# The last gate panel of a three-layer block, split into two halves of the tokens

## The chip, the cores and the metric

One core of a Trainium2 chip runs the whole kernel. The metric is the device time of one execution in microseconds. TensorE (PE) multiplies, VectorE (DVE), ScalarE (ACT) and GpSimd (POOL) work element by element, SyncE (SP) issues the transfers.

## What is computed

Two layers of one network (a gated linear recurrence and a dilated window attention, each with a gated feed-forward block) and then a third, hybrid layer, for 512 tokens of width 1024 in fp32. Only the end of the third layer matters here:

```python
def rmsnorm_2(x, g):
    y = x * lax.rsqrt(jnp.mean(x * x, axis=-1, keepdims=True) + EPS)
    return y * g

    gate = jax.nn.sigmoid(rmsnorm_2(x, g_ple) @ w_ple_gate)
    x = x + gate * (p_i @ w_ple)
    return x
# and over the whole: rmsnorm_2(x, g_final)
```

`w_ple_gate` is 1024 x 1024, `w_ple` 256 x 1024.

## The kernel before

Everything is held transposed: channels on the 128 partitions, in 8 groups `j`, tokens (512) along the free dimension. `h` is the stream of 8 such tiles. Weights come in panels of 128 x 2048 fp32 (1 MB). Each fp32 product is made of three fp32r products: ACT copies the panel to a rounded `w_hi`, POOL makes the rest `w_lo = raw - w_hi`, and the inputs are split in the same way into `u_hi` and `u_lo`. A panel of 8 x 256 channels so takes 48 matmuls of 512 columns: for two output groups (`c` = 0, 1), 8 times `w_hi` by `u_hi` and `w_hi` by `u_lo`, and then 8 times `w_lo` by `u_hi` (`panel`, L1571). Two PSUM banks take a panel's two outputs, and the next panel uses the other two (`pair`). All order is by semaphores and by the order in which each engine's queue is written.

The last stage is the panels `gate` to `gate + 3`. For each panel q, DVE multiplies both banks by the norm's factor `rstd` (L1536), ACT takes the sigmoid in place, DVE multiplies by `side` (the product `p @ w_ple`, made before, L1521) and adds to `h` (L1522), ACT squares `h` into `sq8`, DVE adds the squares into `ssq` and multiplies `h` by the final gain (L1525). In the last panel the first output (`c` = 0) is announced by `last_half` ahead of the second, and its two squares are not added on DVE: `norm(7)` sums over the channels with a matrix of ones by three fp32 matmuls, one of `ssq` and two of `sq8`, into the bank `MS`. An fp32 matmul is issued as two passes.

ACT then takes `rstd = exp(-0.5 * ln(mean + eps))` in two steps that need two tables, with the load of the first written ahead of the last two squares (L1029); the factor is written back to `MS` for DVE and once more to `rstd` for POOL. DVE multiplies six of the eight tiles by it (L1560), POOL the other two (L617), and SP stores the output in six transfers of one or two tiles (L526), each a row of 2 KB a partition and tile, as the products come out.

Of the kernel before, what the change touches and what calls it, by code (L numbers as in the profile page):

```python
# [10 lines left out]
ALU = mybir.AluOpType  # L11
# [3 lines left out]
P = 128  # L15
S = 512
DM = 1024
# [132 lines left out]
def build(nc, wall, x_t, p_t, vecs_d, ident_d, cs_d, lmask_d, amask_d, sel_d, out_t):  # L150
    with ExitStack() as ctx:
# [216 lines left out]
        gate_done = sem("gate_done")  # L368
        side_done = sem("side_done")
        gained = sem("gained")  # L370
        last_half = sem("last_half")
        rstd_out = sem("rstd_out")
        out_ready = sem("out_ready")
        out_ready_pool = sem("out_ready_pool")
# [87 lines left out]
        def by_four(t):  # L462

            return t.rearrange("p (a r) -> p r a", r=TT)

        def rx_banks(t):

            return [PB[n] for n in ((0, 1), (2, 3), (6, 7), (4, 5))[t]]
# [5 lines left out]
        def _(sp):  # L474
# [41 lines left out]
            for p in range(PAN["ple"], PAN["end"]):  # L516
# [2 lines left out]
                sp.dma_start(raw[:, p % 2, :], wall[at]).then_inc(raw_loaded[p % 2], 16)  # L519
            out_v = out_t.rearrange("(k p) s -> p k s", p=P)  # L520

            stores = ((out_ready, 0, 2), (out_ready_pool, 6, 7), (out_ready, 2, 4), (out_ready_pool, 7, 8),
                      (out_ready, 4, 5), (out_ready, 5, 6))
            for ready, a, b in stores:
                sp.wait_ge(ready, b - (OUT_SPLIT if a >= OUT_SPLIT else 0))
                sp.dma_start(out_v[:, a:b, :], h[:, a:b, :]).then_inc(out_stored, 16)  # L526
            sp.wait_ge(out_stored, 16 * len(stores))


# [1 line left out]
        def _(pool):  # L531
# [79 lines left out]
                        fold_keys(p, l)  # L611
            lo_panels(HOUT + 1, PAN["end"])

            pool.wait_ge(gained, KC)
            pool.wait_ge(rstd_out, 1)
            for j in range(OUT_SPLIT, KC):
                nc.gpsimd.tensor_tensor(h[:, j, :], h[:, j, :], rstd[:], ALU.mult).then_inc(out_ready_pool, 1)  # L617

# [1 line left out]
        def _(act):  # L622
# [395 lines left out]
                ins.then_inc(group_free, 1)  # L1018
            conv(PAN["gate"] + 1)
            norm_scale(6)  # L1020
            for q in range(4):
                if q < 2:
                    conv(PAN["gate"] + q + 2)
                for c in range(2):
                    j = 2 * q + c
                    act.wait_ge(pin_ready, j + 1)
                    af(sgate[:, j, :], sgate[:, j, :], ACT.Sigmoid).then_inc(sgate_ready, 1)
                if q == 3:
                    nc.scalar.preload_act_table(ACT.Ln)  # L1029
                for j in (2 * q, 2 * q + 1):  # L1030
                    act.wait_ge(h_ready, KC * 7 + j + 1)
                    squares(7, j)
            act.wait_ge(ms_ready, 8)
            ch.link(af(rstd[:], MS[:], ACT.Ln, bias=eps[:, 0:1], scale=1.0 / DM))
            af(MS[:], rstd[:], ACT.Exp, scale=-0.5).then_inc(rstd_ready, 1)
            act.wait_ge(rstd_ready, 8)
            af(rstd[:], rstd[:], ACT.Exp, scale=-0.5).then_inc(rstd_out, 1)


        @block.vector  # L1040
        def _(dve):
# [473 lines left out]
            residual(PAN["rg_out"], GRP["rg_out"], 1, 5, 5)  # L1515
            ffn(2, 6, 5)

            def gated(j):

                dve.wait_ge(sgate_ready, j + 1)  # L1520
                ch.link(tt(sgate[:, j, :], sgate[:, j, :], side[:, j, :], ALU.mult))  # L1521
                tt(h[:, j, :], h[:, j, :], sgate[:, j, :], ALU.add).then_inc(h_ready, 1)  # L1522

            def last_gain(j):
                ts(h[:, j, :], h[:, j, :], vec(GAIN[7], j), None, ALU.mult).then_inc(gained, 1)  # L1525

            dve.wait_ge(rstd_ready, 7)
            for q in range(4):
                g = GRP["gate"] + q
                for c in range(2):  # L1530
                    j = 2 * q + c
                    if q == 3 and c == 0:
                        dve.wait_ge(last_half, 1)
                    else:
                        dve.wait_ge(panel_done, PAN["gate"] + q + 1)
                    tt(sgate[:, j, :], pair(g)[c][:], rstd[:], ALU.mult).then_inc(pin_ready, 1)  # L1536
                dve.wait_ge(pin_ready, 2 * q + 2)
                if q == 0:
                    dve.wait_ge(group_free, GRP["gate"] + 2)
                dve.sem_inc(group_free, 1)  # L1540
                for j in (2 * q, 2 * q + 1):
                    gated(j)
                if q == 3:
                    break
                for j in (2 * q, 2 * q + 1):
                    dve.wait_ge(sq_ready, SQ0[7] + j + 1)
                    if j == 0:
                        ins = cp(ssq[:], sq8[:, j, :])
                    else:
                        dve.wait_ge(sum_added, SQ0[7] + j)  # L1550
                        ins = tt(ssq[:], ssq[:], sq8[:, j, :], ALU.add)
                    ins.then_inc(sum_added, 1)
                    last_gain(j)
            for j in (KC - 2, KC - 1):
                dve.wait_ge(sq_ready, SQ0[7] + j + 1)
                last_gain(j)
            dve.wait_ge(gained, KC)
            dve.wait_ge(rstd_ready, 8)
            for j in range(OUT_SPLIT):
                tt(h[:, j, :], h[:, j, :], MS[:], ALU.mult).then_inc(out_ready, 1)  # L1560


        @block.tensor
        def _(pe):
# [4 lines left out]
                return c if i is None else i * step + c  # L1569

            def panel(p, g, x_hi, x_lo, i=None, pstep=2, gstep=2, ks=tuple(range(KC)), first=True, last=True,  # L1571
                      inputs=None, m=None, banks=None, norm_at=None, half_done=None):

# [17 lines left out]
                for c in range(2):  # L1593
                    for n, k in enumerate(ks):
                        ins = mm(banks[c][:], w[1][:, n, c * P:(c + 1) * P], x_hi[:, k, :], False,
                                 last and n == nk - 1)
                    if c == 0 and half_done is not None:
                        ins.then_inc(half_done, 1)
                ins.then_inc(panel_done, 1)

            def first_panel():
# [66 lines left out]

            def norm(m):

                if m == 7:
                    pe.wait_ge(sum_added, SQ0[m] + KC - 2)
                    mm(MS[:], ones[:], ssq[:], True, False)
                    for j in (KC - 2, KC - 1):
                        pe.wait_ge(sq_ready, SQ0[m] + j + 1)
                        ins = mm(MS[:], ones[:], sq8[:, j, :], False, j == KC - 1)
                    ins.then_inc(ms_ready, 1)
                    return
                pe.wait_ge(sum_added, SQ0[m] + (2 * KC if m == TWIN else KC))
                ins = mm(MS[:], ones[:], ssq[:])  # L1680
                if m == TWIN:
                    ins = mm(PB[5][:], ones[:], ssq2[:])
                if m in (0, 2):
                    for t in range(TT):
                        ins = mm(PB[5][:, t:t + 1], near(ssq, t), ones[:, 0:1])
                if m == 2:
                    for t in range(TT):
                        ins = mm(PB[5][:, TT + t:TT + t + 1], far(ssq, t), ones[:, 0:1])
                ins.then_inc(ms_ready, 1)

            def near(t, n):
                return t[:, n * P:(n + 1) * P]
# [309 lines left out]
            norm(6)  # L2002
            panel(PAN["gate"], GRP["gate"], u_hi, u_lo, inputs=(u_ready, KC * 6))
            for q in range(1, 4):
                panel(PAN["gate"] + q, GRP["gate"] + q, u_hi, u_lo, half_done=last_half if q == 3 else None)
            norm(7)


# [100 lines left out]
```

## Time and profile before

| | |
|---|---|
| Time, median of 3 runs (lowest to highest) | 2210.27 us (2207.42 to 2211.67) |
| Time of the profiled execution | 2211.5 us |
| Its span, from the first to the last instruction | 2209.7 us |
| Mean granted TensorE clock | 0.99 |
| PE busy | 2167.8 us, 98% |
| POOL, DVE, ACT busy | 51%, 46%, 34% |
| DMA | 203.15 MB, 92 GB/s over the span |

Times inside the execution are counted in us from the span's start. A matmul's busy time holds its way through the array too, so the distance from start to start tells what a further one costs. The idle time of an engine is listed with what ended it.

### The profile page before, as it was taken

To read this page: it belongs to the slowest core of one execution; us is meant where nothing else is said; L and a number is where in the kernel's file an instruction comes from. 1 tells how busy PE (TensorE), PEld (TensorE's weight loads), DVE (VectorE), ACT (ScalarE), POOL (GpSimd) and SP (SyncE) were. 2 spreads that over 40 slices of the span, in tenths; PEclk is the share of its full clock that TensorE was granted. 3 is DMA by queue.
4 is the path that set the end of the run, shared out by engine and by line. 5 is a ranking of instruction groups with operands and counts; after the bars stand their busy time and mean duration, and the time that the engine had idled before them with its cause. 6 is when DMAs were issued, how large, how long until landed. Compare 5 with 4: busy or idle time off the path is not lost.

```text
span 2209.7 us, 25588 instructions
## 1 busy us (share of the span) xinstructions
PE 2167.8 (98%) x9910; PEld 1805.0 (82%) x9910; DVE 1013.6 (46%) x1150; ACT 743.9 (34%) x843; POOL 1124.8 (51%) x811
## 2 busy tenths in 40 slices
PE   9999989999999999999999999999999999999997
PEld 8888868888888888978888888887888788888885
DVE  6365645444322344353555523553478445553225
ACT  5234343222222445453222223523443332222233
POOL 5455426555555433336555555544566455555452
PEclk9999999999999999999999999999999999999998
DMA  4221103222223221213222232222222222222321
GB/s 173 75 76 44 53 23 111 95 95 97 108 99 111 89 80 74 77 58 134 95 95 95 95 109 100 96 96 94 95 95 95 95 96 95 95 95 105 114 95 57
DMA packets 30501, 203.15 MB, mean 92 GB/s; under 512 B 3300, under 2 KB 3556, under 8 KB 6632
## 3 DMA queue, kind: packets, MB, share of 16 engines
q1 hardware_dynamic: 30440, 202.29, 25.8%
q8 instruction: 44, 0.72, 0.1%
q14 instruction: 17, 0.14, 0.0%
HBM read 200.18 MB, written 2.10 MB: 92 GB/s over the span
## 4 chain that ended last, share of the span: by engine, by line
PE 95%; ACT 2%; DVE 2%; issue 1%; DVEq 0%; POOL 0%; ACTq 0%; POOLq 0%
PE bank L1566 94%; ACT L626 1%; ACT w_hi L626 0%; ACT rstd L626 0%; DVE forget L1157 0%; PE bank L1846 0%; DVE un L1228 0%; DVE un L1231 0%; DVE q_dec L1188 0%; DVE h L1560 0%; ACT u_hi L626 0%; PE bank L1867 0%; DVE scores L1207 0%; ACT sq L626 0%; DVE o_hi L1232 0%
## 5 line engine op out<-in xcount | busy, mean ns | idle before, releaser
L537 POOL TENSOR_TENSOR w_lo<-raw,w_hi 128x512 fp32r<-128x512 f32 x680 | 977.4, 1468 | 921.0 <-ACT w_hi L626 921.0
L1566 PE MATMUL bank<-u_hi,w_hi 128*128 128x512 f32 x1952 | 769.2, 394 | 0.8 <-PE bank L1566 0.8
L1566 PE MATMUL bank<-u_lo,w_hi 128*128 128x512 f32 x1952 | 761.2, 390 | 0.0
L626 ACT ACTIVATE w_hi<-raw 128x2048 fp32r<-128x2048 f32 (+1 forms) x189 | 358.8, 1899 | 968.2 <-PE bank L1566 962.5
L1566 PE MATMUL bank<-u_hi,w_lo 128*128 128x512 f32 x1952 | 487.3, 389 | 0.0
L1566 PEld LDWEIGHTS bank<-u_hi,w_hi 128*128 128x128 f32 x1952 | 367.5, 188 | 79.4 <-issue 4.2
L1566 PEld LDWEIGHTS bank<-u_lo,w_hi 128*128 128x128 f32 x1952 | 367.5, 188 | 77.7 <-issue 2.6
L1566 PEld LDWEIGHTS bank<-u_hi,w_lo 128*128 128x128 f32 x1952 | 366.6, 188 | 76.5
L1566 PE MATMUL bank<-act_hi,w_hi 128*128 128x512 f32 x528 | 205.4, 389 | 0.0
L1566 PE MATMUL bank<-act_lo,w_hi 128*128 128x512 f32 x528 | 205.4, 389 | 0.0
L1070 DVE TENSOR_TENSOR h<-h,bank 128x512 f32<-128x512 f32 x48 | 30.8, 684 | 309.9 <-PE bank L1566 309.9
L1092 DVE TENSOR_TENSOR sq<-bank,rstd 128x512 f32<-128x512 f32 x66 | 45.7, 692 | 269.0 <-PE bank L1566 236.8
L1566 PE MATMUL bank<-act_hi,w_lo 128*128 128x512 f32 x528 | 125.5, 389 | 0.0
L1096 DVE TENSOR_TENSOR un<-un,sq 128x512 f32<-128x512 f32 x66 | 88.0, 1334 | 76.0 <-ACT sq L626 76.0
L1566 PEld LDWEIGHTS bank<-act_lo,w_hi 128*128 128x128 f32 x528 | 99.1, 188 | 20.6
L1566 PEld LDWEIGHTS bank<-act_hi,w_lo 128*128 128x128 f32 x528 | 99.1, 188 | 20.6
L1566 PEld LDWEIGHTS bank<-act_hi,w_hi 128*128 128x128 f32 x528 | 99.1, 188 | 20.5
L556 POOL TENSOR_TENSOR w_lo<-raw,w_hi 128x512 fp32r<-128x512 f32 x64 | 91.2, 1450 | 37.5 <-ACT w_hi L626 29.4
L1098 DVE TENSOR_TENSOR act_lo<-un,act_hi 128x512 f32 x66 | 101.0, 1530 | 8.1
L1061 DVE TENSOR_TENSOR ssq<-ssq,sq 128x512 f32<-128x512 f32 x56 | 81.0, 1447 | 30.4 <-ACT sq L626 26.4
L626 ACT ACTIVATE u_hi<-h,vecs 128x512 fp32r<-128x512 f32 x56 | 37.6, 719 | 162.0 <-DVE h L1070 160.4
L1097 DVE CAST act_hi<-un 128x512 f32 x66 | 82.3, 1247 | 9.7 <-DVE un L1096 3.7
(252 smaller groups left out, 2167.2 us busy)
## 6 DMA issues: line engine op xcount, KB each, us to landing
raw<-wall SPq DMA_DIRECT2D x186, 1024.0 KB, 4.8
h<-x_t SPq DMA_DIRECT2D x3, 512.0 KB, 8.4
out_t<-h SPq DMA_DIRECT2D x2, 512.0 KB, 3.3
out_t<-h SPq DMA_DIRECT2D x4, 256.0 KB, 3.4
raw<-wall SPq DMA_DIRECT2D x2, 256.0 KB, 4.6
h<-x_t SPq DMA_DIRECT2D x2, 256.0 KB, 3.9
raw<-wall SPq DMA_DIRECT2D x1, 512.0 KB, 7.6
lmask_f<-lmask_in SPq DMA_DIRECT2D x1, 512.0 KB
```

Source lines behind the costliest of these rows:

```text
L537: ins = nc.gpsimd.tensor_tensor(w_lo[:, s, c], raw[:, s, c], w_hi[:, s, c].bitcast(F32), ALU.subtract)
L556: ins = nc.gpsimd.tensor_tensor(w_lo[:, s, c], raw[:, s, c], w_hi[:, s, c].bitcast(F32), ALU.subtract)
L626: return nc.scalar.activation(out, in_, func, **k)
L1061: ins = tt(total[:], total[:], sq[:, n % 2, :], ALU.add)
L1070: tt(h[:, j, :], h[:, j, :], pair(g0 + q)[c][:], ALU.add).then_inc(h_ready, 1)
L1092: tt(sq[:, s, :], pair(g)[0][:], rstd[:], ALU.mult).then_inc(sgin_ready, 1)
L1096: ch.link(tt(un[:, s, :], un[:, s, :], sq[:, s, :], ALU.mult))
L1097: ch.link(cp(act_hi[:, i * 2 + s, :], un[:, s, :]))
L1098: tt(act_lo[:, i * 2 + s, :], un[:, s, :], act_hi[:, i * 2 + s, :].bitcast(F32), ALU.subtract).then_inc(act_ready, 1)
L1566: return nc.tensor.matmul(out, lhsT, rhs, start=start, stop=stop, skip_group_check=True)
```

## The change

The last gate panel is worked off in two halves of the tokens, 256 columns each. PE first makes both outputs of tokens 0 to 255 in the banks of `pair`, then the two outputs of tokens 256 to 511 in the banks 5 and 6; between these two stands the sum of the first half, and behind them nine fp32 matmuls of 128 columns whose results are not used, and the second half's sum, into bank 7. Each of the four pieces is announced on `last_part`. The factor, the products of DVE and POOL and the stores are made for each half; a store now has a row of 1 KB a partition and tile. In all panels of the stage the sigmoid becomes `0.5 * (1 + tanh(x / 2))`: ACT takes the tanh, DVE's two products become fused ones with a constant. The table of exp and tanh is loaded ahead of the stage, and at the end the tables of ln and exp are each loaded twice.

```diff
     return t.rearrange("p (a r) -> p r a", r=TT)
+def tokens(t):
+    return slice(t * S // 2, (t + 1) * S // 2)
+def part_bank(t, c):
+    return PB[5 + c] if t else pair(GRP["gate"] + 3)[c]
+def sum_bank(t):
+    return PB[7] if t else MS
...
     out_v = out_t.rearrange("(k p) s -> p k s", p=P)
-    stores = ((out_ready, 0, 2), (out_ready_pool, 6, 7), (out_ready, 2, 4), (out_ready_pool, 7, 8),
-              (out_ready, 4, 5), (out_ready, 5, 6))
-    for ready, a, b in stores:
-        sp.wait_ge(ready, b - (OUT_SPLIT if a >= OUT_SPLIT else 0))
-        sp.dma_start(out_v[:, a:b, :], h[:, a:b, :]).then_inc(out_stored, 16)
+    stores = ((0, 0, 2), (0, 2, 4), (0, 6, 8), (0, 4, 6), (1, 0, 2), (1, 2, 4), (1, 6, 8), (1, 4, 6))
+    for t, a, b in stores:
+        if a < OUT_SPLIT:
+            sp.wait_ge(out_ready, OUT_SPLIT * t + b)
+        else:
+            sp.wait_ge(out_ready_pool, (KC - OUT_SPLIT) * (t + 1))
+        sp.dma_start(out_v[:, a:b, tokens(t)], h[:, a:b, tokens(t)]).then_inc(out_stored, 16)
...
     lo_panels(HOUT + 1, PAN["end"])
-    pool.wait_ge(gained, KC)
-    pool.wait_ge(rstd_out, 1)
-    for j in range(OUT_SPLIT, KC):
-        nc.gpsimd.tensor_tensor(h[:, j, :], h[:, j, :], rstd[:], ALU.mult).then_inc(out_ready_pool, 1)
+    for t in range(2):
+        pool.wait_ge(gained, OUT_SPLIT + 2 * (t + 1))
+        pool.wait_ge(rstd_out, t + 1)
+        for j in range(OUT_SPLIT, KC):
+            x = h[:, j, tokens(t)]
+            nc.gpsimd.tensor_tensor(x, x, rstd[:, tokens(t)], ALU.mult).then_inc(out_ready_pool, 1)
...
     norm_scale(6)
-    for q in range(4):
+    nc.scalar.preload_act_table_set("exp_and_others")
+    for q in range(3):
         if q < 2:
             conv(PAN["gate"] + q + 2)
         for c in range(2):
             j = 2 * q + c
             act.wait_ge(pin_ready, j + 1)
-            af(sgate[:, j, :], sgate[:, j, :], ACT.Sigmoid).then_inc(sgate_ready, 1)
-        if q == 3:
-            nc.scalar.preload_act_table(ACT.Ln)
+            af(sgate[:, j, :], sgate[:, j, :], ACT.Tanh, scale=0.5).then_inc(sgate_ready, 1)
         for j in (2 * q, 2 * q + 1):
             act.wait_ge(h_ready, KC * 7 + j + 1)
             squares(7, j)
-    act.wait_ge(ms_ready, 8)
-    ch.link(af(rstd[:], MS[:], ACT.Ln, bias=eps[:, 0:1], scale=1.0 / DM))
-    af(MS[:], rstd[:], ACT.Exp, scale=-0.5).then_inc(rstd_ready, 1)
-    act.wait_ge(rstd_ready, 8)
-    af(rstd[:], rstd[:], ACT.Exp, scale=-0.5).then_inc(rstd_out, 1)
+    def part_gate(t, c):
+        act.wait_ge(pin_ready, 6 + 2 * t + c + 1)
+        x = sgate[:, 6 + c, tokens(t)]
+        af(x, x, ACT.Tanh, scale=0.5).then_inc(sgate_ready, 1)
+    def part_square(t, c):
+        act.wait_ge(h_ready, KC * 7 + 6 + 2 * t + c + 1)
+        af(sq8[:, 6 + c, tokens(t)], h[:, 6 + c, tokens(t)], ACT.Square).then_inc(sq_ready, 1)
+    def last_log(t):
+        act.wait_ge(ms_ready, 8 + t)
+        ch.link(af(rstd[:, tokens(t)], sum_bank(t)[:, tokens(t)], ACT.Ln, bias=eps[:, 0:1], scale=1.0 / DM))
+    def last_factor(t):
+        af(sum_bank(t)[:, tokens(t)], rstd[:, tokens(t)], ACT.Exp, scale=-0.5).then_inc(rstd_ready, 1)
+    def last_factor_out(t):
+        act.wait_ge(rstd_ready, 8 + t)
+        af(rstd[:, tokens(t)], rstd[:, tokens(t)], ACT.Exp, scale=-0.5).then_inc(rstd_out, 1)
+    part_gate(0, 0)
+    part_gate(0, 1)
+    part_square(0, 0)
+    part_square(0, 1)
+    part_gate(1, 0)
+    nc.scalar.preload_act_table(ACT.Ln)
+    part_square(1, 0)
+    last_log(0)
+    nc.scalar.preload_act_table_set("exp_and_others")
+    last_factor(0)
+    part_gate(1, 1)
+    last_factor_out(0)
+    nc.scalar.preload_act_table(ACT.Ln)
+    part_square(1, 1)
+    last_log(1)
+    nc.scalar.preload_act_table_set("exp_and_others")
+    last_factor(1)
+    last_factor_out(1)
...
     ffn(2, 6, 5)
-    def gated(j):
-        dve.wait_ge(sgate_ready, j + 1)
-        ch.link(tt(sgate[:, j, :], sgate[:, j, :], side[:, j, :], ALU.mult))
-        tt(h[:, j, :], h[:, j, :], sgate[:, j, :], ALU.add).then_inc(h_ready, 1)
-    def last_gain(j):
-        ts(h[:, j, :], h[:, j, :], vec(GAIN[7], j), None, ALU.mult).then_inc(gained, 1)
+    def gated(j, n, cut):
+        dve.wait_ge(sgate_ready, n + 1)
+        x = sgate[:, j, cut]
+        ch.link(stt(x, x, 1.0, side[:, j, cut], ALU.add, ALU.mult))
+        stt(h[:, j, cut], x, 0.5, h[:, j, cut], ALU.mult, ALU.add).then_inc(h_ready, 1)
+    def last_gain(j, n, cut):
+        dve.wait_ge(sq_ready, SQ0[7] + n + 1)
+        ts(h[:, j, cut], h[:, j, cut], vec(GAIN[7], j), None, ALU.mult).then_inc(gained, 1)
     dve.wait_ge(rstd_ready, 7)
-    for q in range(4):
+    for q in range(3):
         g = GRP["gate"] + q
+        dve.wait_ge(panel_done, PAN["gate"] + q + 1)
         for c in range(2):
-            j = 2 * q + c
-            if q == 3 and c == 0:
-                dve.wait_ge(last_half, 1)
-            else:
-                dve.wait_ge(panel_done, PAN["gate"] + q + 1)
-            tt(sgate[:, j, :], pair(g)[c][:], rstd[:], ALU.mult).then_inc(pin_ready, 1)
+            tt(sgate[:, 2 * q + c, :], pair(g)[c][:], rstd[:], ALU.mult).then_inc(pin_ready, 1)
         dve.wait_ge(pin_ready, 2 * q + 2)
         if q == 0:
             dve.wait_ge(group_free, GRP["gate"] + 2)
         dve.sem_inc(group_free, 1)
         for j in (2 * q, 2 * q + 1):
-            gated(j)
-        if q == 3:
-            break
+            gated(j, j, slice(0, S))
...
             ins.then_inc(sum_added, 1)
-            last_gain(j)
-    for j in (KC - 2, KC - 1):
-        dve.wait_ge(sq_ready, SQ0[7] + j + 1)
-        last_gain(j)
-    dve.wait_ge(gained, KC)
-    dve.wait_ge(rstd_ready, 8)
-    for j in range(OUT_SPLIT):
-        tt(h[:, j, :], h[:, j, :], MS[:], ALU.mult).then_inc(out_ready, 1)
+            last_gain(j, j, slice(0, S))
+    def part_scaled(t, c):
+        dve.wait_ge(last_part, 2 * t + c + 1)
+        tt(sgate[:, 6 + c, tokens(t)], part_bank(t, c)[:, tokens(t)], rstd[:, tokens(t)], ALU.mult)\
+            .then_inc(pin_ready, 1)
+    def part_gated(t, c):
+        gated(6 + c, 6 + 2 * t + c, tokens(t))
+    def part_gain(t, c):
+        last_gain(6 + c, 6 + 2 * t + c, tokens(t))
+    def part_out(t):
+        dve.wait_ge(gained, 6)
+        dve.wait_ge(rstd_ready, 8 + t)
+        for j in range(OUT_SPLIT):
+            x = h[:, j, tokens(t)]
+            tt(x, x, sum_bank(t)[:, tokens(t)], ALU.mult).then_inc(out_ready, 1)
+    part_scaled(0, 0)
+    part_scaled(0, 1)
+    part_gated(0, 0)
+    part_gated(0, 1)
+    part_scaled(1, 0)
+    part_gated(1, 0)
+    part_gain(0, 0)
+    part_gain(0, 1)
+    part_scaled(1, 1)
+    part_gated(1, 1)
+    part_out(0)
+    part_gain(1, 0)
+    part_gain(1, 1)
+    part_out(1)
...
         ins.then_inc(ms_ready, 1)
+    def last_sum(t):
+        pe.wait_ge(sum_added, SQ0[7] + 6)
+        mm(sum_bank(t)[:, tokens(t)], ones[:], ssq[:, tokens(t)], True, False)
+        for c in range(2):
+            pe.wait_ge(sq_ready, SQ0[7] + 6 + 2 * t + c + 1)
+            ins = mm(sum_bank(t)[:, tokens(t)], ones[:], sq8[:, 6 + c, tokens(t)], False, c == 1)
+        ins.then_inc(ms_ready, 1)
+    def last_gates(p, g):
+        w = [t[:, p % 2, :].rearrange("p (k c) -> p k c", c=HALF) for t in (w_hi, w_lo)]
+        def part(t, c, k, v, x, first, last):
+            return mm(part_bank(t, c)[:, tokens(t)], v[:, k, c * P:(c + 1) * P], x[:, k, tokens(t)], first, last)
+        pe.wait_ge(hi_ready, p + 1)
+        pe.wait_ge(group_free, g + 1)
+        for c in range(2):
+            for k in range(KC):
+                part(0, c, k, w[0], u_hi, k == 0, False)
+                part(0, c, k, w[0], u_lo, False, False)
+        pe.wait_ge(lo_ready, p + 1)
+        for c in range(2):
+            for k in range(KC):
+                ins = part(0, c, k, w[1], u_hi, False, k == KC - 1)
+            ins.then_inc(last_part, 1)
+        for c in range(2):
+            for k in range(KC):
+                part(1, c, k, w[0], u_hi, k == 0, False)
+                part(1, c, k, w[0], u_lo, False, False)
+                ins = part(1, c, k, w[1], u_hi, False, k == KC - 1)
+            ins.then_inc(last_part, 1)
+            if c == 0:
+                last_sum(0)
...
     for q in range(1, 4):
-        panel(PAN["gate"] + q, GRP["gate"] + q, u_hi, u_lo, half_done=last_half if q == 3 else None)
-    norm(7)
+        if q < 3:
+            panel(PAN["gate"] + q, GRP["gate"] + q, u_hi, u_lo)
+    last_gates(PAN["gate"] + 3, GRP["gate"] + 3)
+    for _ in range(9):
+        mm(part_bank(0, 0)[:, 0:P], ones[:], ones[:])
+    last_sum(1)
...
```

## Rows read from the trace of the kernel before

**Rows 1.** The page: the chain that ended last, share of the span by engine.

```profile
PE 95%; ACT 2%; DVE 2%; issue 1%; DVEq 0%; POOL 0%; ACTq 0%; POOLq 0%
```

**Rows 2.** The chain in order of time: start us, us, what.

```profile
2146.68 44.69 PE bank L1566 x194
...
2191.39 0.70 DVE sgate L1536
...
2192.76 1.28 ACT L1029
...
2194.05 0.64 ACT sq L626
...
2194.74 3.67 PE bank L1566 x4
...
2199.14 1.28 ACT L626
...
2200.43 0.61 ACT bank L626
...
2202.42 2.39 DVE h L1560 x4
```

**Rows 3.** SP in order of time, 2201 to 2203: the first store.

```profile
2202.45 0.40 SPq L526 DMA_DIRECT2D out_t<-h  x1
```

**Rows 4.** Stretches, busy by engine, then PEclk, DMA share, GB/s.

```profile
2203.00:2204.00 1.00, 0.00 (x0) 0.00 (x0) 1.00 (x3) 0.00 (x0) 1.00 (x2) 0.50 0.64 242
...
2208.00:2209.00 1.00, 0.00 (x0) 0.00 (x0) 0.00 (x0) 0.00 (x0) 0.00 (x0) 0.50 0.87 332
```

**Rows 5.** The same for the stretch of the final sum.

```profile
2194.75:2198.40 3.65, 3.64 (x4) 1.16 (x4) 1.12 (x3) 0.63 (x1) 0.00 (x0) 0.54 0.00 0
```

**Rows 6.** PE in order of time: start us, us, instructions, idle before.

```profile
2187.55 3.80 PE L1566 MATMUL bank<-u_hi,w_lo 128*128 128x512 f32 x16
2191.19 1.02 PE L1566 MATMUL bank<-ssq,ones 128*128 128x512 f32 x2
2194.74 3.66 PE L1566 MATMUL bank<-sq,ones 128*128 128x512 f32 x4 [2.53 <-ACT sq L626]
```

**Rows 7.** PE and its weight loads at 85 us, in order of time.

```profile
85.44 1.98 PEld L1566 LDWEIGHTS bank<-q_dec,key 128*128 128x128 f32 x16
85.66 1.95 PE L1566 MATMUL bank<-q_dec,key 128*128 128x128 f32 x16
```

**Rows 8.** Groups by shape over the span: busy us, mean ns of one.

```profile
L1566 PE MATMUL bank<-q_dec,key 128*128 128x128 f32 x448 | 56.2, 280 | 8.1 <-DVE q_dec L1188 7.0 <-DVE scores L1203 1.1
...
L1566 PEld LDWEIGHTS bank<-u_hi,w_hi 128*128 128x128 f32 x1952 | 367.5, 188 | 79.4 <-issue 4.2 <-DVE u_lo L1048 0.2
...
L1463 DVE SCALAR_TENSOR_TENSOR h<-h,vecs,rstd 128x512 f32<-128x512 f32 x8 | 5.9, 744 | 0.0
...
L1320 DVE TENSOR_TENSOR s_a<-bank,amask 128x512 f32<-128x512 f32 x8 | 5.5, 686 | 17.2 <-PE bank L1566 16.8 <-DVE aqk L1305 0.2
...
L1323 DVE TENSOR_TENSOR s_b<-bank,amask 128x384 f32<-128x384 f32 x4 | 2.2, 543 | 0.0
...
L626 ACT ACTIVATE pt_a<-bank 128x512 f32<-128x512 f32 x4 | 2.4, 591 | 0.0
L626 ACT ACTIVATE pt_b<-bank 128x384 f32<-128x384 f32 x4 | 2.0, 491 | 5.5 <-PE bank L1848 5.5
...
L617 POOL TENSOR_TENSOR h<-h,rstd 128x512 f32<-128x512 f32 x2 | 2.5, 1272 | 23.8 <-ACT rstd L626 23.8
```

**Rows 9.** ACT in order of time: the table load ahead of the sigmoids.

```profile
2160.74 1.28 ACT L626 ACT_TABLE_LOAD   x1
```

**Rows 10.** DVE in order of time: end of the panel before the last.

```profile
2186.23 0.48 DVE L1525 TENSOR_SCALAR h<-h,vecs 128x512 f32<-128x512 f32 x1
```

**Rows 11.** DMA queue in 2202:2210 and in 2154:2162: packets, MB, share.

```profile
q1 hardware_dynamic: 1120, 2.10, 69.8%
...
q1 hardware_dynamic: 144, 1.05, 38.5%
```

More of the change, by code:

```diff
@@ L370, in build @@
         gained = sem("gained")
-        last_half = sem("last_half")
+        last_part = sem("last_part")
         rstd_out = sem("rstd_out")
@@ L1571, in panel @@
             def panel(p, g, x_hi, x_lo, i=None, pstep=2, gstep=2, ks=tuple(range(KC)), first=True, last=True,
-                      inputs=None, m=None, banks=None, norm_at=None, half_done=None):
+                      inputs=None, m=None, banks=None, norm_at=None):
                 s, nk = p % 2, len(ks)
@@ L1596, in panel @@
                                  last and n == nk - 1)
-                    if c == 0 and half_done is not None:
-                        ins.then_inc(half_done, 1)
                 ins.then_inc(panel_done, 1)
@@ L1669, in norm @@
             def norm(m):
[L1671 to L1678, printed above, removed]
                 pe.wait_ge(sum_added, SQ0[m] + (2 * KC if m == TWIN else KC))
```

## Prediction

> **What bounds the kernel now.** I read the page first. TensorE (PE) holds 95% of the chain that ended last [rows 1], so nothing that another engine does beside a running panel of weights can cost or give time; only where PE has nothing to do does the clock on the wall belong to someone else. The chain in order of time shows the last such place [rows 2]: PE streams without a break from 2146.68 to 2191.36, and from there to the span's end at 2209.72, 18.3 us, the chain goes through DVE, ACT, one sum on PE, ACT again, DVE and the stores. The change touches that tail and the panel ahead of it.
>
> The tail has two parts. **Factor part**, 2191.36 to 2201.04, 9.7 us [rows 2]: scaling of the last gates 0.70, sigmoid (0.65 to the next row), a table load 1.28, a square 0.64, the sum over channels 3.67, logarithm (0.70 to the next row), a table load 1.28, exponential 0.61, and hand-overs of a few hundredths each. **Output part**, 2201.04 to 2209.72, 8.7 us: six products on DVE (two done at 2202.42; SP issues the first store at 2202.45 [rows 3]), then 2.1 MB to HBM. The stretches of one us [rows 4] show the DMA engines full from 2203.36 (0.64 of the stretch up to 2204) to 2208.87 (0.87 of the stretch from 2208); DVE is through at 2204.8. So the stores bound the output part: 0.9 us from issue to first data, 5.5 us of data, 0.85 us of landing and closing.
>
> The sum takes 3.67 us for four passes because the granted clock is 0.54 in it, near all of it at the 1.2 GHz level [rows 5]; PE had stood still for 2.53 us before. Two passes of the same kind took 1.02 us just before that pause [rows 6].
>
> **The change, part by part.**
>
> *Half-wide matmuls.* 48 matmuls of 512 columns become 96 of 256. At 512 columns one starts every 0.227 us (sixteen in 3.80 us, the last one's own 0.39 us off, over fifteen) [rows 6]. No fp32r matmul of fewer columns is in the trace. The nearest rows are fp32 matmuls of 128 columns, whose two passes make 256 column times: sixteen in 1.95 us, 0.28 us long each, so one every 0.111 us, each with its own weight load, sixteen loads in 1.98 us [rows 7, 8]. From below, 0.111 us gives 96 x 0.111 = 10.7 us, a shade under the 48 x 0.227 = 10.9 us of now. From above there are two bounds: no weight load starts before the last is over, 0.188 us [rows 8], 18.0 us; or the width doesn't count at all, 0.227 us, 21.8 us. Column counts and loads of the 0.111 us row are the same as here, so I take 0.115 us: 11.0 us.
>
> *A sum and a wait between the parts.* Six fp32 passes over 256 columns, half of 0.5 us each [rows 6], 0.22 us, make 1.3 us, plus what PE waits for the squares. It lies on PE's path, ahead of the last 24 matmuls.
>
> *Half-wide work elsewhere.* DVE: 0.686 us at 512, 0.543 at 384, so about 0.40 at 256, one every 0.32 where they follow each other (now four in 2.39 us, 0.60 each) [rows 2, 8]. ACT: 0.591 and 0.491, so 0.39 from PSUM and about 0.41 from SBUF (0.63 now); POOL between half and the whole of 1.27, I take 0.7 [rows 8]. The fused DVE products with a constant replace plain ones; with column operands they took 0.744 against 0.686 [rows 8], so nothing to 0.06 us each; nothing taken.
>
> *Tables.* The sigmoid's load (1.28 us at 2160.74 [rows 9]) goes. ACT has nothing else due there, DVE's next panel product waits for PE, and PE is not waiting: worth nothing. At the end there are four loads instead of two, 1.28 us each [rows 2, 9]. Behind each load everything of ACT queues: the square of (1,0), the logarithm, the gate of (1,1), its square.
>
> Now the chain. Part (t, c) is token half t, channel half c.
> 1. PE begins the last panel's last sixteen matmuls at 2187.55 [rows 6], so the panel 32 x 0.227 us earlier, at 2180.3. 40 and 48 matmuls later, at 2185.1 and 2186.0 with 0.2 us to drain, (0,0) and (0,1) are there. But DVE's list for the panel before ends at 2186.71 [rows 10], so DVE is late by 1.6 us.
> 2. DVE scales both to 2187.45; ACT's gates to 2187.85; DVE's four products from 2187.55 to 2189.2; ACT's squares to 2188.8 and 2189.6. DVE then scales (1,0) to 2189.5, ACT's gate ends at 2189.95, DVE's products at 2190.85.
> 3. PE has (1,0) at 2185.82 + 24 x 0.115 = 2188.6, makes its sum from there, waits some 0.2 us for the second square, ends it at 2190.1, and ends (1,1) at 2190.1 + 2.76 = 2192.85, drained at 2193.05. Before, the last matmul was through at 2191.36: PE is 1.7 us later.
> 4. ACT: load to 2191.25, square (1,0) to 2191.65, logarithm (0) to 2192.05, load to 2193.35, factor (0) to 2193.75. DVE's scaled (1,1) is there at 2193.45, so ACT and PE tie within 0.3 us. Gate (1,1) to 2194.1, factor for POOL to 2194.4, load to 2195.7, square (1,1) to 2196.1 (its product was ready at 2194.95: the load ends last here).
> 5. PE: eighteen filler passes to 2194.85, sum (1) of the sums and (1,0) to 2195.7, the last 0.43 us from 2196.15, done at 2196.75, if the clock stays at 2.4 GHz. It has no longer pause than 0.5 us, against 2.5 us before the fall now [rows 6]. Logarithm (1) to 2197.3, load to 2198.6, factor (1) to 2199.0.
>
> So the factor is there 2.0 us earlier: 1.7 us lost on PE's side against 3.7 us won, since 9.7 us become 6.0.
>
> 6. Output. The first half's six products (DVE from 2194.95 to 2196.9), POOL's two and four stores, 1 MB, run inside ACT's and PE's last steps and are gone by 2200. Of the second half, two products are done at 2199.8, against 2202.42: 2.6 us earlier (2.0, and 0.6 for the narrower products). Of data 1 MB is left, but in packets of 1 KB. 1024 packets of 2 KB (and 96 small ones) took 0.698 x 8 us x 16 engines = 89 us, at most 87 ns each [rows 11]. A packet of 1 KB lies between half of that (43.5 ns) and the whole; packets of 8 KB ran at 38.5% x 128 us = 49 us a MB [rows 11], no faster a byte than those of 2 KB, so a packet's fixed part is small and I take 48 ns: 64 an engine, 3.1 us against 5.5. That is 2.4 us less. POOL's products (2199.6 to 2201.0) and the last DVE pair (2201.1) are issued before the queue runs dry at 2203.
>
> **Sum:** 2.6 + 2.4 = 5.0 us. The span goes from 2209.7 to 2204.7; the profiled execution took 2211.5, 1.8 us around its span, so 2206.5. The median shown is 2210.27, 1.2 us under the profiled execution, so I forecast 2205.3, 0.22% faster. I call a change told from none at 0.2%, 4.4 us, and this sits almost on it.
>
> On the table loads a page speaks against the change. The row has the load 1.28 us and the next instruction 0.01 us behind it [rows 2]. The Trainium skill (ScalarE: Activation LUTs, What ACT_TABLE_LOAD costs) adds a drain of about 1.38 us to every switch, 2.66 us in all. By that the four loads would put the factor some 5.5 us later than in my chain and the gain would be gone; this trace has no such drain.
>
> **Rivals.**
> - *A: the stores don't shrink.* 1 KB packets cost what 2 KB ones do, 87 ns. Data of the second half takes 5.5 us, the gain is 2.6 us, 2207.7. For it: no 1 KB packet is in the trace. Against it: the 8 KB row. Chance 0.14.
> - *B: the clock falls all the same* in the last passes. Filler to 2196.85 and six passes of 0.43 us to 2199.5 instead of 2196.75: 2.8 us back, a gain of 2.2 us, 2208.1. Against it: no pause like that of [rows 6] is left. Only the last square's passes slow would cost 0.4 us. Chance 0.10 for the whole.
> - *C: the half-wide matmul isn't half as long,* the other side. At 0.188 us the last part is done 6.8 us later, table loads of half 0 hide, and the end is 1.7 us later than now, 2212: no change. At 0.227 us the end comes 5.4 us later, 2215.7, slower. It decides from a start-to-start of 0.17 us (gain nothing), and is slower by 0.2% from about 0.215. Against it: the 0.111 us rows. Chance 0.09, 0.05 of it slower.
> - *D: close together, each of the four table loads stops ACT for twice its 1.28 us.* The factor is 5.1 us later than in my chain: 2210.4, no change. Against it: 0.01 us behind every load that the trace has. Chance 0.03. The drain rule of the Trainium skill is of this kind.
> - The forecast, with hand-overs off by up to 1.5 us either way: 0.64.
>
> **How the numbers follow.** The forecast alone spans 2203.8 to 2207; its centre lies 0.5 us on the faster side of the 2205.85 that 0.2% asks, and hand-overs that I left out only add, so a bit over two thirds of its 0.64 count as faster and the rest as no change. A, B, D and most of C are no change. Faster 0.46, same 0.48, slower 0.06. Range 2203.4 to 2209.2: from the forecast's early side, through A and B; C and D lie outside.
>
> **What would show it.** In the changed kernel's rows: 256-column fp32r matmuls 0.11 to 0.12 us apart; PE's last real matmul near 2192.9; granted clock 1.00 to 2196.7; the second half's exponential done near 2199.0; first store of half 1 near 2199.8; DMA share full for about 3 us, not 5.5. What makes it wrong: a pitch above 0.12 us, packets above 60 ns, a clock below 1 in the filler, or a wait of PE for the squares of half 0 well over 0.2 us, as DVE is already late there.

## The result, and the profile after

| | before | changed |
|---|---|---|
| Median | 2206.49 us of 19 runs | 2202.97 us of 19 runs |
| Lowest to highest | 2204.74 to 2211.67 | 2201.63 to 2205.21 |
| Mean | 2207.5 | 2203.0 |
| Span, profiled | 2209.7 (that run: 2211.5) | 2200.6 (that run: 2202.2) |

The ratio is 0.998, 95% interval 0.9973 to 0.9987: some 3 to 6 us faster. Between the medians lie 3.5 us, less than the 5.0 that were forecast and less than the 4.4 that the prediction asks of a change; and 2202.97 lies 0.4 us under the range of 2203.4 to 2209.2. The median of before over 19 runs is 3.8 us lower than the median of the three that the forecast started from.

The two spans differ by 9.1 us, and half of that lies ahead of anything that the tail can touch. The last panel's first matmul starts at 2180.30 in the profile of before and at 2175.79 here, 4.5 us earlier:

```profile
2180.30 0.39 PE L1566 MATMUL bank<-u_hi,w_hi 128*128 128x512 f32 x1
```

From there to the end it was 29.4 us and is 24.8: 4.6 us. This stretch, from the last panel's first matmul to the span's end, is called the tail below. The 4.5 us ahead of it go with the clock: up to there the trace of before has three stretches of 3.4 us at half clock more than that of the changed kernel, two of them in the one fall shown below.

PE in order of time in the changed kernel (start, duration, what, count, idle before):

```profile
2175.79 0.28 PE L1642 MATMUL bank<-u_hi,w_hi 128*128 128x256 f32 x1
2175.91 0.28 PE L1642 MATMUL bank<-u_lo,w_hi 128*128 128x256 f32 x1
...
2188.49 0.28 PE L1642 MATMUL bank<-u_hi,w_lo 128*128 128x256 f32 x1
2188.61 2.17 PE L1642 MATMUL bank<-ones 128*128 128x128 f32 x18
2190.62 0.60 PE L1642 MATMUL bank<-ssq,ones 128*128 128x256 f32 x2
2191.05 1.42 PE L1642 MATMUL bank<-sq,ones 128*128 128x256 f32 x4
```

The first two rows start 0.120 us apart: twice as many matmuls as in [rows 6], spaced a little over half as wide. Four passes of the final sum, now over 256 columns, end at 2192.47, 1.42 us after their start with the last wait in it, against 3.66.

The chain in order of time at the end of the changed kernel (start, us, what; of the hand-overs, 0.01 to 0.04 us each, only one is shown):

```profile
2185.52 1.28 ACT L1077
2186.81 0.42 ACT sq L640
2187.23 0.37 ACT rstd L640
2187.61 1.28 ACT L1080
2188.91 0.39 ACT bank L640
2189.29 0.39 ACT sgate L640
2189.68 0.31 ACT rstd L640
2190.01 1.28 ACT L1084
2191.30 0.42 ACT sq L640
2191.73 0.04 issue
2191.77 0.71 PE bank L1642 x2
2192.51 0.48 ACT rstd L640
2193.00 1.28 ACT L1087
2194.30 0.40 ACT bank L640
```

Where [rows 2] went through one sum of 3.67 us and two loads, this chain goes through ACT alone for 6.2 us, then through two passes on PE and ACT again. All four loads lie on it, 1.28 us each, with 0.01 us behind each. The factor is ready at 2194.70, the stores of the second half begin at 2195.57 (SP in order of time):

```profile
2195.57 0.37 SPq L538 DMA_DIRECT2D out_t<-h  x1
```

Stretches of the changed kernel (busy by engine, PEclk, DMA share, GB/s), and the DMA queue's row (packets, MB, share) from 2194 to the end:

```profile
2196.00:2197.00 1.00, 0.00 (x0) 0.00 (x0) 0.86 (x3) 0.00 (x0) 0.69 (x2) 0.50 0.54 175
2197.00:2198.00 1.00, 0.00 (x0) 0.00 (x0) 0.00 (x0) 0.00 (x0) 0.00 (x0) 0.50 1.05 347
2198.00:2199.00 1.00, 0.00 (x0) 0.00 (x0) 0.00 (x0) 0.00 (x0) 0.00 (x0) 0.50 0.99 337
2199.00:2200.60 1.60, 0.00 (x0) 0.00 (x0) 0.00 (x0) 0.00 (x0) 0.00 (x0) 0.50 0.34 118
```

```profile
q1 hardware_dynamic: 1752, 1.68, 75.0%
```

Data runs from 2196.46 to 2199.54, 3.1 us instead of the 5.5 of [rows 4]. A share of 75.0% of 6.6 us on 16 engines is 79.2 us for 1640 packets of 1 KB and 112 small ones: 48 ns a packet at most.

### The profile page after: what moved, and what is told of

Read it like the earlier page. It is cut to its first block, busy times and chain, and to the rows that moved or that the text cites. A ratio compares the mean times of both kernels' runs of the same rounds, so it can differ in the third digit from the quotient of the medians.

```text
span 2200.6 us, 25760 instructions
## 1 busy us (share of the span) xinstructions
PE 2163.6 (98%) x9982; PEld 1805.9 (82%) x9982; DVE 1017.1 (46%) x1164; ACT 746.5 (34%) x852; POOL 1125.9 (51%) x813
## 4 chain that ended last, share of the span: by engine, by line
PE 93%; DVE 3%; ACT 3%; issue 1%; DMA 0%; SPq 0%; DVEq 0%; ACTq 0%
PE bank L1642 92%; ACT w_hi L640 1%; ACT L640 1%; ACT rstd L640 0%; DMA h<-x_t 0%; DVE forget L1209 0%; PE bank L1948 0%; DVE un L1280 0%; DVE sgate L1574 0%; DVE un L1283 0%; DVE q_dec L1240 0%; ACT u_hi L640 0%; DVE h L1575 0%; ACT sq L640 0%; DVE ssq L1599 0%
## 5 line engine op out<-in xcount | busy, mean ns | idle before, releaser
L1642 PE MATMUL bank<-u_hi,w_hi 128*128 128x512 f32 (+1 forms) x1968 | 771.2, 392 | 1.9 <-DVE u_lo L1100 1.1
L1642 PE MATMUL bank<-u_lo,w_hi 128*128 128x512 f32 (+1 forms) x1968 | 762.9, 388 | 0.0
L1642 PE MATMUL bank<-u_hi,w_lo 128*128 128x512 f32 (+1 forms) x1968 | 490.0, 388 | 0.0
L568 POOL TENSOR_TENSOR w_lo<-raw,w_hi 128x512 fp32r<-128x512 f32 x64 | 91.2, 1448 | 37.5 <-ACT w_hi L640 29.4
```

Source lines behind the costliest of these rows:

```text
L568: ins = nc.gpsimd.tensor_tensor(w_lo[:, s, c], raw[:, s, c], w_hi[:, s, c].bitcast(F32), ALU.subtract)
L1642: return nc.tensor.matmul(out, lhsT, rhs, start=start, stop=stop, skip_group_check=True)
```

## The experiments

Two theories about the missed level went on record first. *L:* in some executions of before the clock falls after a pause of PE far upstream, and the tail has no part in the spread. *U:* the change itself takes this fall away. Stretches 1725 to 1750 of the two profiles, before and then changed (PEclk is the figure before the last two):

```profile
1725.00:1750.00 25.00, 22.30 (x86) 17.86 (x85) 11.81 (x12) 7.77 (x9) 10.02 (x7) 0.86 0.21 80
```

```profile
1725.00:1750.00 25.00, 22.30 (x99) 18.15 (x98) 12.04 (x13) 7.35 (x10) 12.01 (x8) 1.00 0.21 67
```

PE stands still for 2.7 us in both; the clock falls after it in one, and 13 matmuls fewer get done in these 25 us, 3.0 us at 0.227.

### The upstream pause filled, in both kernels

```diff
+            for _ in range(13):
+                mm(PB[7][:, 0:P], ones[:], ones[:])
             residual("rg_out", m_hi, m_lo, (0, KC), (mg_ready, 0))
```

> The kernel before, with 13 unused fp32 matmuls of 128 columns (26 passes, 2.9 us at 0.111 us) ahead of the stage rg_out, in which PE stands still for 2.7 us at 1731.9. Theory L (level): the executions of before spread from 2204.7 to 2211.7 us because in some of them the clock falls after that pause (6.8 us at half clock in the profiled one, none in the profile of the change); the tail has no part in it. Then here no execution shows a half clock between 1720 and 1750, the spread narrows to about 2 us, and the median lies near the lower group of before, 2204.5 to 2206.5. Rival U (upstream gain): the change itself removes that fall, by what it alters ahead of or inside the stage; then the filler, which gives PE as much work as it takes away waiting, changes neither the median nor the spread of before by more than 1 us, or the fall comes all the same.

Measured: 2206.65 us over eleven executions, one of which took 6552 us; the other ten have a median of 2206.39 (2205.08 to 2208.83), beside 2206.63 for before. The ratio is 0.9999 (0.999 to 1.0009). In the profile PE has no pause between 1725 and 1750 and the clock is 1.00:

```profile
1725.00:1750.00 25.00, 25.00 (x122) 20.92 (x122) 12.09 (x14) 7.34 (x10) 12.06 (x8) 1.00 0.21 68
```

The median hardly moved, and the spread is 3.8 us where L put down about 2; what went is the group at the top. Of the 104 runs of before in all four sets 19 took over 2209 us; of the 31 of the three kernels with this filler and the old order of the end none did. So the fall comes in one execution of five or six, if the runs over 2209 are those that have it, and costs about 3 us. The first three runs had 2211.67, 2210.27 and 2207.42; before's other 16 in that set had four above 2209.

This profile held something else. The chain through the final sum, in the kernel before with the upstream filler:

```profile
2190.79 2.11 PE bank L1566 x4
2192.90 0.02 issue
2192.93 0.69 ACT rstd L626
```

The same four passes after the same pause took 2.11 us, not the 3.67 of [rows 2]: here the clock held. The tail, from this row to the span's end at 2204.2, is 27.8 us, not 29.4:

```profile
2176.36 0.39 PE L1566 MATMUL bank<-u_hi,w_hi 128*128 128x512 f32 x1
```

So the tail does have a part in the spread, against L.

> The changed kernel with the same 13 matmuls ahead of rg_out. Theory L: few of its executions had the fall, so the filler gives under 1 us (2201.5 to 2203), and the difference to the kernel before with the filler is the tail's alone, 4.2 to 5.0 us. Rival U: the difference between the two kernels with the filler is well under 4 us or over 6, since the change's own effect upstream is gone.

Measured: 2202.13 us (2200.65 to 2203.74), ratio 0.998 (0.9971 to 0.9989); 4.3 us under the ten executions of the kernel before with the same filler. The gain is there with the upstream pause gone in both kernels, so U is refuted: the change doesn't live from it. The tail in the profile begins with this row, and is 24.8 us once more:

```profile
2175.49 0.28 PE L1642 MATMUL bank<-u_hi,w_hi 128*128 128x256 f32 x1
```

All further experiments but the next one hold this upstream filler too, beside the edit that is shown.

### Tanh gates alone

```diff
+            nc.scalar.preload_act_table_set("exp_and_others")
-                    af(sgate[:, j, :], sgate[:, j, :], ACT.Sigmoid)...
+                    af(sgate[:, j, :], sgate[:, j, :], ACT.Tanh, scale=0.5)...
-                ch.link(tt(sgate[:, j, :], sgate[:, j, :], side[:, j, :], ALU.mult))
-                tt(h[:, j, :], h[:, j, :], sgate[:, j, :], ALU.add)...
+                ch.link(stt(sgate[:, j, :], sgate[:, j, :], 1.0, side[:, j, :], ALU.add, ALU.mult))
+                stt(h[:, j, :], sgate[:, j, :], 0.5, h[:, j, :], ALU.mult, ALU.add)...
```

> The kernel before with only the tanh gates: tanh in place of the sigmoid, the fused DVE products, and the table of exp loaded ahead of the stage. The theory of the forecast: the sigmoid's 1.28 us load at 2160.7 goes and nothing waits for it, within 0.5 us of before; from the last panel's first matmul to the span's end 29.4 us as now. Rival: the earlier start of DVE's list brings it out of the late start of the panels behind it, and the tail gets 1.3 us shorter.

Measured: 2206.57 us, ratio 0.9998 (0.9989 to 1.0007). The tail of its profile is 29.4 us as in before, with the clock fallen in the sum:

```profile
2193.18 3.63 PE bank L1567 x4
```

Worth nothing, as expected.

### The early stores taken away

```diff
-            stores = ((0, 0, 2), (0, 2, 4), (0, 6, 8), (0, 4, 6), (1, 0, 2), (1, 2, 4), (1, 6, 8), (1, 4, 6))
+            stores = ((1, 0, 2), (1, 2, 4), (1, 6, 8), (1, 4, 6))
-                sp.dma_start(out_v[:, a:b, tokens(t)], h[:, a:b, tokens(t)]).then_inc(out_stored, 16)
+                sp.dma_start(out_v[:, a:b, :], h[:, a:b, :]).then_inc(out_stored, 16)
```

> The changed kernel with the filler ahead of rg_out, with the four stores of the first half left out of their place and the second half's four stores taking whole rows of 512 tokens (packets of 2 KB, 2.1 MB in one go at the end). The forecast's theory: the first half's stores are hidden and worth 2.4 us at the end, data lasts 5.5 us again instead of 3.1, so 2.0 to 2.4 us over the same kernel with the early stores. Rival: the early stores hardly matter since SP's issues or the landing bind, under 1 us.

Measured: 2206.11 us, ratio 0.9996 (0.9987 to 1.0005), 4.0 us over the changed kernel with the filler. The profile says how much of that is the stores. Its second factor:

```profile
2195.52 0.39 ACT L640 ACTIVATE bank<-rstd 128x256 f32<-128x256 f32 x1
```

It ends at 2195.91, 8.2 us ahead of the span's end at 2204.1, against 5.9 us in the changed kernel: 2.3 us, the forecast's 2.4. The rest of the 4.0 is more than the expectation allowed; it lies upstream, where this profile has two more stretches of half clock. Without its early stores the change is worth nothing that the medians can tell.

### The filler between the last gates and the sum, and the width of the matmuls

```diff
-            for _ in range(9):
-                mm(part_bank(0, 0)[:, 0:P], ones[:], ones[:])
             last_sum(1)
```

> The changed kernel with the filler ahead of rg_out, without the nine unused matmuls between the last gates and the second half's sum. Theory: they only keep the clock, and the stand they fill (2.0 us less the passes on what is ready) is short; so either the clock holds and the end comes within 0.2 us, or it falls and the last passes take twice as long, 0.4 us later for the last square's, up to 0.9 us if the four before it are hit. Rival: they delay the sum, and without them the end comes 0.3 us or more earlier.

Measured: 2203.35 us, ratio 0.9984 (0.9974 to 0.9993). PE waits in the place of the filler, and the clock still holds:

```profile
2193.18 0.70 PE L1642 MATMUL bank<-sq,ones 128*128 128x256 f32 x2 [2.14 <-ACT sq L640]
```

From the last gate matmul's end to the span's end it is 11.8 us with and without them. So as far as this one profile shows, the nine matmuls do nothing; the median is 1.2 us higher, less than one step of the 1.6 us in which the times lie.

```diff
+            def both(c, k, v, x, first, last):
+                for t in range(2):
+                    cut = slice(t * S // 2, (t + 1) * S // 2)
+                    ins = mm(pair(g)[c][:, cut], v[:, k, c * P:(c + 1) * P], x[:, k, cut], first, last)
+                return ins
```

This `both` takes the place of each matmul of the last panel, in the old order and into the same two banks. The last gates that this kernel yields are not those of the layer: it is read for its times alone.

> The kernel before with the filler ahead of rg_out and the last gate panel as 96 matmuls of 256 columns in the old order, all else whole. With the 0.120 us from start to start of the changed kernel's profile the panel takes 11.5 us against 10.9, so from its first matmul to the span's end 0.6 us more than 27.9 (clock held in the sum) or 29.4 us (clock fallen). Rival C of the forecast, a start to start of 0.188 us in this order, would add 7 us.

Measured: 2207.42 us, ratio 0.9998 (0.9989 to 1.0008). In its profile the panel starts at 2174.78, and the sum, with the clock held, follows:

```profile
2184.73 1.72 PE L1566 MATMUL bank<-u_hi,w_lo 128*128 128x256 f32 x13
2186.29 1.02 PE L1566 MATMUL bank<-ssq,ones 128*128 128x512 f32 x2
2189.84 2.09 PE L1566 MATMUL bank<-sq,ones 128*128 128x512 f32 x4 [2.53 <-ACT sq L626]
```

11.51 us of panel, 0.120 us a matmul, and a tail of 28.5 us to the span's end at 2203.3: 0.7 us over the kernel with whole matmuls and the clock held. Rival C is refuted in this order of work too.

### A filler in the old tail

```diff
                 if m == 7:
+                    for _ in range(12):
+                        mm(PB[7][:, 0:P], ones[:], ones[:])
                     pe.wait_ge(sum_added, SQ0[m] + KC - 2)
```

> The kernel before with the filler ahead of rg_out and 12 unused fp32 matmuls (24 passes, 2.7 us) between the last gates and the final sum. Theory S (the sum's clock is a matter of the single execution, 2.11 us for four passes in one profile and 3.67 in two): here the sum never runs at the lower level, the tail from the last panel's first matmul is 27.9 us in the profile, and the median falls by 0.5 to 1.0 us against the same kernel without it. Rival: nothing in the time, since the fall is rare outside the profiled executions.

Measured: 2205.3 us (2203.86 to 2206.96), ratio 0.9997 (0.9988 to 1.0006), beside before at 2206.39. PE in order of time:

```profile
2186.32 2.84 PE L1566 MATMUL bank<-ones 128*128 128x128 f32 x24
2189.00 1.02 PE L1566 MATMUL bank<-ssq,ones 128*128 128x512 f32 x2
2189.87 2.09 PE L1566 MATMUL bank<-sq,ones 128*128 128x512 f32 x4
```

From the last gate matmul's end to the end of the span it is 16.8 us, as in the other profile with the clock held, against 18.35 us in the profile of before. The median lies 1.1 us under both before and the kernel with the upstream filler alone, a little more than the 0.5 to 1.0 that S gave, but inside the interval.

Of the four profiles of the old tail without this filler the clock fell in two and held in two. That it is a matter of chance isn't shown by them: it fell in the two kernels without the upstream filler and held in the two with it. Against the upstream filler as the cause speak the medians. Had it held the clock of every sum, it should have lowered before's by up to 1.55 us, and it lowered it by 0.2; and the two kernels with it lie 4.3 us apart, nearer to the 4.6 us of the tails with the fall than to the 3.0 without.

### A further version

Logarithm and exponential need two loads only because two table sets were asked for; one set holds both. With it there are three loads at the end in place of four; besides, POOL's factor of half 0 comes before the last gate, and two of half 0's products come ahead of the last gated one:

```diff
             part_gate(1, 0)
-            nc.scalar.preload_act_table(ACT.Ln)
+            nc.scalar.preload_act_table_set("natural_log_exp_and_others")
             part_square(1, 0)
             last_log(0)
-            nc.scalar.preload_act_table_set("exp_and_others")
             last_factor(0)
+            last_factor_out(0)
+            nc.scalar.preload_act_table_set("exp_and_others")
             part_gate(1, 1)
-            last_factor_out(0)
-            nc.scalar.preload_act_table(ACT.Ln)
+            nc.scalar.preload_act_table_set("natural_log_exp_and_others")
             part_square(1, 1)
             last_log(1)
-            nc.scalar.preload_act_table_set("exp_and_others")
             last_factor(1)
...
             part_scaled(1, 1)
+            part_out(0, 0, 2)
             part_gated(1, 1)
-            part_out(0)
+            part_out(0, 2, OUT_SPLIT)
```

> The changed kernel with the filler ahead of rg_out, with the table set that holds both ln and exp in place of the two single ones (three loads at the end instead of four, one instead of two behind the last gate's square), the first half's factor for POOL ahead of the last gate, and two of the first half's six products ahead of the last gated product. From the profile's rows: the last gate 0.35 us later (a load in front of it), the second factor 0.9 us earlier; the stores start 1.9 us earlier, so the DMA engines are free in time, and the end comes 0.9 us earlier: 2201.2 against 2202.1. Rival: DMA bound, 0.4 us. If a load of this set takes longer than 1.28 us, nothing.

Measured: 2202.13 us (2199.51 to 2202.89), ratio 0.9976 (0.9967 to 0.9985). ACT in order of time:

```profile
2188.30 0.42 ACT L640 ACTIVATE sgate<-sgate 128x256 f32<-128x256 f32 x1
2188.73 1.28 ACT L1084 ACT_TABLE_LOAD   x1
2190.03 0.42 ACT L640 ACTIVATE sq<-h 128x256 f32<-128x256 f32 x1
2191.23 0.47 ACT L640 ACTIVATE rstd<-bank,eps 128x256 f32<-128x256 f32 x1 [0.79 <-PE bank L1642]
2191.74 0.39 ACT L640 ACTIVATE bank<-rstd 128x256 f32<-128x256 f32 x1
```

The exponential follows the logarithm with no load between. From the last gate matmul's end it is 10.8 us to the end, 1.0 us less than in the changed kernel, against 0.9 expected. The median doesn't show it: it is that of the changed kernel with the upstream filler, 2202.13, where 2201.2 was expected. The second factor is ready 4.9 us behind the last gate matmul's end instead of 5.9, with one load less between the two; what the other two edits bring by themselves was not tested. The same kernel a second time:

> The kernel with three table loads and early products once more, beside its neighbour. The tail in the profile is 1.0 us shorter than the changed kernel's in the first run; theory: again 10.8 us from the last real matmul's end to the span's end, whatever the falls upstream; time 2199.5 to 2203, in steps of 1.6 us.

Measured: 2200.96 us (2199.46 to 2202.77), ratio 0.9974 (0.9965 to 0.9983), and again 10.8 us from the last gate matmul's end to the end. It has the lowest median of all; that it beats the changed kernel is shown by the 1.0 us in two profiles, not by the intervals, which overlap. Beside it ran the same with fillers near 970 us:

```diff
             for hd in range(6, AH):
+                if hd >= 9:
+                    pe.wait_ge(oraw_ready, AH)
+                    for _ in range(3):
+                        mm(PB[2][:, 0:P], ones[:], ones[:])
                 factor(hd)
```

> The kernel with three table loads and early products, plus three unused matmuls (six passes, 0.66 us) ahead of each of the last three factor matmuls of the attention stage, where PE waits 0.9 and 0.5 us for DVE near 970 us and the clock has been at half for 6.8 us from there in six of the nine profiles seen. Theory L (the spread and the level of all these kernels are falls of the clock after thin stretches of PE): if the fillers hold the clock there, one or two steps of 1.6 us go, 2198 to 2200.5. Rival: the matmuls of four rows around them don't hold it, and the time is that of the same kernel without them, or up to 0.7 us more.

The expectation counted the profiles wrongly: in the ten up to then the half clock near 970 lasted 6.8 us in eight and 3.4 us in two. Measured: 2201.7 us (2197.82 to 2206.12), ratio 0.9977 (0.9966 to 0.9989); in its profile the half clock lasts 10.2 us there, and one of the fillers runs at it:

```profile
971.71 1.14 PE L1642 MATMUL bank<-ones 128*128 128x128 f32 x6
...
973.93 1.65 PE L1642 MATMUL bank<-ones 128*128 128x128 f32 x6
```

The median missed the expected 2198 to 2200.5, and the spread got wider, down and up. In this profile three short bursts between matmuls of four rows don't hold the clock; but it is that of one of the four slower executions. The three fastest, 2197.82 to 2198.84, lie under all 21 of the same kernel without the bursts (2199.46 at the least), and no trace shows what their clock did.

## Why the prediction was wrong

**The step that failed is the base,** "the median shown is 2210.27, 1.2 us under the profiled execution, so I forecast 2205.3". The gain was set on a level that 19 runs put 3.8 us lower. Three runs from 2207.42 to 2211.67 were taken as the kernel's level. The level itself is steady: four sets of 19 to 33 runs have medians of 2206.39 to 2206.63. What lifts a run over 2209 us is, as the filler shows, a fall of the clock upstream, seen in the profile of before between 1725 and 1750 us and gone with the filler. With 19 such runs in 104, two of three come out like that about once in eleven draws: bad luck, but the 4.3 us between the three runs were there to be seen. From 2206.49 the same 5.0 us would have given 2201.5, and the range, moved along, 2199.6 to 2205.4: the result would lie in it, 1.5 us over the forecast.

**The remaining 1.5 us** points at a term of the sum: "The sum takes 3.67 us for four passes because the granted clock is 0.54 in it". I took the fall as given in every execution of before. It is there in two profiles of four, and worth 1.55 us. With the fall the tail shrinks by 4.6 us (29.4 to 24.8), without it by 3.0 (27.8 to 24.8). So 0.4 of the 1.5 us is shown: even with the fall the tail shrinks by 0.4 less than forecast. For the other 1.1 us a share of executions without the fall is a likely cause and not a shown one: 3.5 us between the medians lies between 3.0 and 4.6, but so does the 4.3 with the upstream filler in both kernels.

The other steps, counted from the last panel's first matmul:

| Step | forecast | profile after |
|---|---|---|
| from matmul to matmul | 0.115 us | 0.120 us |
| last gate matmul done | 12.75 | 12.98 |
| second factor ready | 18.7 | 18.9 |
| first store of half 1 | 19.5 | 19.8 |
| a 1 KB packet | 48 ns | 48 ns at most |
| data of half 1 | 3.1 us | 3.1 us |
| span's end | 24.4 | 24.8 |

- Parts 1 to 5 ran as written within 0.4 us, with ACT and PE tied at the last gate and the load, not the product, last at the last square. Only the wait of PE for the squares of half 0, put at 0.2 us, isn't there:

```profile
2184.43 0.59 PE L1642 MATMUL bank<-ssq,ones 128*128 128x256 f32 x2
2184.86 1.05 PE L1642 MATMUL bank<-sq,ones 128*128 128x256 f32 x4
2185.56 0.47 PE L1642 MATMUL bank<-u_hi,w_hi 128*128 128x256 f32 x1
```

- The tail was 0.4 us longer than forecast: 0.2 us up to the last gate (0.5 us of pitch, less what the sum in between took under the 1.5 us put down for it), and 0.2 us of landing at the end.
- The pitch came out right on a wrong reading. The sixteen rows of [rows 7] are single passes of 128 columns, of eight matmuls; they are not sixteen matmuls whose two passes add up to 256 columns. A pass of plain fp32 takes twice as long a column here (0.43 us for the two passes of `ssq` over 256 columns above) as an fp32r matmul (0.227 us for 512). That its 128 columns cost about what 256 columns of fp32r do is luck; half of 0.227 us would have given the same.
- The stores' step held: 2.3 us in the profile against 2.4. Of a gain in the tail of 3.0 to 4.6 us that is half or more. Splitting the factor part brought the rest, 0.7 us (clock held before) to 2.3 us (clock fallen before).
- Rivals A, B and C don't occur in the profiles. Against B the prediction named the missing pause; but the pause of 2.1 us without the nine matmuls didn't bring the clock down either, in that profile.
- Rival D is refuted: four loads lie within 9 us, with 0.01 us behind each, and the chain is 0.2 us off mine. The Trainium skill (ScalarE: Activation LUTs, What ACT_TABLE_LOAD costs) adds a drain of about 1.38 us to every switch of sets; the trace disagrees, with those 0.01 us.
- The tanh gates were costed at nothing and brought nothing.

**Open** stays why the clock falls after a pause in one profile and not in another: pauses of 2.5 us before the old sum did both, and so did the 2.7 us upstream. How often it fell in the timed runs can only be read from their steps of about 1.6 us, not from a trace of each.

## What to carry to other kernels

Where the end of a kernel is a burst of stores at full bandwidth, half of the output stored while the other half is still being worked on is worth its transfer time, here 2.3 us, even at twice as many packets. A stage at half clock in one profile need not be so in the next execution: price it from both levels. A forecast in microseconds needs the level of many runs; where only a few are shown, their spread is added to the range. Half-wide matmuls cost 6% more here (0.240 us for two against 0.227), which is little for starting the next engine earlier.

## What the runs showed of the hardware

- Times lie in steps: before at about 2205.1, 2206.5, 2208.3, 2210 and 2211.5 us. A stretch of 3.4 us at half clock costs about 1.5 to 1.6 us (3.0 us for the 6.8 us upstream, 1.55 us in the old sum).
- After a PE pause of about 2.5 us the clock fell in two profiles and held in two; after the 2.7 us upstream it fell in two and held in one; after 2.1 us it held in one.
- A load of the set with both ln and exp takes 1.28 us like the others, and an exponential behind a logarithm then needs none.
- 1 KB packets in a store ran at 337 to 347 GB/s, 2 KB ones at 371 to 387.
